# A hybrid encoder layer: sixteen modulation units each moved behind the next W_in block

## The edit

Units 8 to 23 keep their order, and each is made one W_in block later: unit 8 stands behind the transposes that follow blocks 0 and 1 (at n = 1) instead of ahead of them, unit 9 behind block 2, and so on; unit 15 stands behind block 8, unit 22 and then unit 23 behind block 15. The wait for the drained bank moves with unit 16, from behind block 8 to behind block 9. VectorE's `mod_rows(1, dve_row)` moves from the end of the v stage to the first step of the p stage, behind the split of block 9's low weights and the copy of the last transposed v columns. SP's code is not changed; its loads wait for the count of units that have been made.

```
+            def mod_unit_at(k):
+                pe.wait_ge(s_m[k % 2], 16 * (k // 2 + 1))
+                mod_unit(modraw[:, k % 2, :, :], k % KC)
...
-                pe.wait_ge(s_m[n % 2], 16 * (n // 2 + 1))
-                mod_unit(modraw[:, n % 2, :, :], n)
+                if n:
+                    mod_unit_at(n - 1)
...
-                pe.wait_ge(s_m[n % 2], 16 * (5 + n // 2))
-                if n == 0:
+                if n == 1:
                     pe.wait_ge(dve_row, 1)
-                mod_unit(modraw[:, n % 2, :, :], n)
+                mod_unit_at(7 + n)
+                if n == 7:
+                    mod_unit_at(15)
...
-            mod_rows(1, dve_row)
...
                 if n == 0:
                     v_rows(7)
+                    mod_rows(1, dve_row)
```

## The program it belongs to

```
mod = silu(c) @ w_mod + b_mod                  # six rows of 1024 for each request
shift1, scale1, gate1, shift2, scale2, gate2 = mod
h = LN(x) * (1 + scale1) + shift1
z = h @ W_in -> [u | v | p | gate_A | gate_B]  # 1024 x 5120
A = gelu(u) * (W_s LN(gelu(v)) + b)
B = pool_scale * W_g(meanpool_w(p) - p)        # w = 2, 4, 8, 16
t = (sig(g_A) * A W_a + sig(g_B) * B W_b) W_out
x = LN(alpha * x + gate1 * t)
h = LN(x) * (1 + scale2) + shift2
f = MoE(h)                                     # 32 experts, top 1 group of 4, top 2 experts
y = LN(alpha * x + gate2 * f)
```

## Where the time went without the edit

| | us |
|---|---|
| median of 3 runs | 971.19 |
| lowest and highest run | 966.35, 971.86 |
| span of the profiled execution | 969.2 |
| PE busy in it | 917.5 (95%) |
| DVE busy | 382.5 (39%) |
| ACT busy | 244.7 (25%) |
| POOL busy | 113.2 (12%) |

### Its profile

How to read it: one execution, slowest core, us unless ns; L and a number is a source line. 1 busy time by engine, 2 the same in 40 slices (tenths; PEclk the granted TensorE clock), 3 DMA queues, 4 the chain that set the end, 5 groups by cost and what they waited for, 6 DMA issues and landing times.

```text
span 969.2 us, 11484 instructions
## 1 busy us (share of the span) xinstructions
PE 917.5 (95%) x4257; PEld 541.0 (56%) x4257; DVE 382.5 (39%) x666; ACT 244.7 (25%) x357; POOL 113.2 (12%) x142
## 2 busy tenths in 40 slices
PE   3789999999999999999999999999997999999994
PEld 2467776888888888787444444434443443444331
DVE  4522434456344236798632232223232221332135
ACT  2422233442233235445410111001010110111024
POOL 2120257100001100000000000000000000000031
PEclk9799999999999999999999999999999999999997
DMA  9984763346455822908999999999999799999964
GB/s 369 340 273 168 260 217 132 130 174 254 180 190 172 226 87 87 296 8 336 389 389 417 430 423 429 427 427 426 426 427 426 292 429 425 428 427 426 422 270 141
DMA packets 47509, 295.51 MB, mean 305 GB/s; under 512 B 5046, under 2 KB 7190, under 8 KB 32082
## 3 DMA queue, kind: packets, MB, share of 16 engines
q1 hardware_dynamic: 37216, 263.99, 67.4%
q0 software_dynamic: 9616, 29.02, 9.1%
q10 hardware_dynamic: 610, 1.66, 0.5%
HBM read 275.81 MB, written 23.09 MB: 308 GB/s over the span
## 4 chain that ended last, share of the span: by engine, by line
PE 85%; DVE 3%; ACT 3%; issue 2%; DMA 2%; SPq 2%; DVEq 0%; ACTq 0%
PE bank L609 83%; DMA modraw<-in_w_mod 2%; PE bank L880 2%; SPq L382 2%; ACT x_rows L1110 2%; DVE wo_lo L1680 0%; PE bank L666 0%; DVE y_second L2087 0%; DVE y_second L2100 0%; ACT w_hi L1110 0%; PE bank L898 0%; DVE bank L2095 0%; DVE yout L1975 0%; DVE g_a L1697 0%; DVE res L1740 0%
## 5 line engine op out<-in xcount | busy, mean ns | idle before, releaser
L609 PE MATMUL bank<-up_w,x_t 128*64 128x512 f32 x512 | 225.0, 592 | 0.0
L609 PE MATMUL bank<-gate_w,x_t 128*64 128x512 f32 x512 | 225.0, 592 | 0.0
L609 PEld LDWEIGHTS bank<-gate_w,x_t 128*64 128x64 f32 x512 | 70.1, 137 | 143.1 <-issue 143.1
L609 PE MATMUL bank<-h_hi,w_hi 128*128 128x512 f32 x320 | 126.8, 396 | 1.6 <-ACT h_hi L1144 1.6
L609 PE MATMUL bank<-h_hi,w_lo 128*128 128x512 f32 x320 | 126.6, 396 | 0.0
L609 PE MATMUL bank<-h_lo,w_hi 128*128 128x512 f32 x320 | 125.2, 399 | 0.0
L609 PE MATMUL bank<-down_w,hid_t 128*64 128x512 f32 x512 | 118.8, 606 | 6.0 <-issue 5.1
L1344 ACT ACTIVATE sg_hid<-bank 64x512 f32<-64x512 f32 x33 | 19.6, 593 | 350.3 <-PE bank L609 350.3
L1957 DVE TENSOR_TENSOR sg_hid<-bank,sg_hid 64x512 f32<-64x512 f32 x32 | 22.2, 695 | 201.6 <-ACT sg_hid L1344 201.5
L1515 DVE TENSOR_TENSOR w_lo<-raw,w_hi 128x1024 fp32r<-128x1024 f32 x56 | 68.7, 1228 | 78.7 <-ACT w_hi L1110 78.6
L581 POOL DMA_INDIRECT round_y<-yout,store_row x31 | 31.3, 1009 | 487.1 <-DVE yout L1975 460.8
(11 more groups left out here) (319 smaller groups left out, 1107.8 us busy)
## 6 DMA issues: line engine op xcount, KB each, us to landing
down_w<-in_w_exp_down SPq DMA_DIRECT2D x32, 2048.0 KB, 17.9
gate_w<-in_w_exp_gate SPq DMA_DIRECT2D x30, 2048.0 KB, 15.8
up_w<-in_w_exp_up SPq DMA_DIRECT2D x30, 2048.0 KB, 20.4
modraw<-in_w_mod SPq DMA_DIRECT2D x24, 1024.0 KB, 8.2
raw<-in_w_in SPq DMA_DIRECT2D x9, 2048.0 KB, 9.7
round_y<-zrow POOLq DMA_DIRECT2D x6, 2048.0 KB, 7.7
raw<-in_w_branch_b SPq DMA_DIRECT2D x2, 2048.0 KB, 9.4
raw<-in_w_branch_a SPq DMA_DIRECT2D x2, 2048.0 KB, 10.5
```

The costliest lines, as they stand in the source:

```text
L609: return pe.matmul(out, lhsT, rhs, start=start, stop=stop, skip_group_check=True)
```

## Measured

Run time went down by 0.56%.

The changed kernel takes 964.96 us in the median (12 runs) against 970.36 for the kernel before in the same comparison (12 runs); the ratio is 0.9944, 95% interval 0.9927 to 0.9961. That is 5.4 us less (3.8 to 7.1), faster by 0.6%, inside one per cent. The forecast was 966.9, a gain of 4.3 from a median of 971.19 over three runs; of the 1.94 us between 966.9 and 964.96, 0.83 is that starting median and 1.1 the gain. The profiled span went from 969.2 to 964.6.

The account below looks back on a forecast made before the run. TensorE (PE) was taken to set the time, 83% of the span being matmul work. The 2.71 us wait plus 1.41 and 0.17 of slow clock make 4.29; 971.19 - 4.3 = 966.9 us, range 962.0 to 971.5.

Parts of the forecast that it names:

- The stall on unit 10: PE waits 2.71 us for unit 10's load ahead of block 3; wait and slow clock behind it go, together 4.29 us.
- the slow stretch: Low granted clock behind the wait: 1.41 us lost in block 3 and 0.17 in unit 10, claimed to go with it.
- the sum: The 2.71 us wait plus slow clock in block 3 (1.41) and unit 10 (0.17): 4.29 us less in all.
- The other loads and VectorE's addition at nothing: Other modulation loads, W_in loads behind them and VectorE's later addition of the second group of rows: each claimed to cost zero.
- 2.8 was worked out: Cover of unit 10's load after the change: landing at 64.7, wanted at 67.5, 2.8 us of room.
- A whole block and more (over 7 us): Time claimed for a modulation load issued at a unit's end until its own unit, against 4.7 us per late load.
- The 0.38 us of cover at block 2: Block 2 would start at 54.28, its low weights end at 53.90: 0.38 us left, overrun at most some tenths.
- What stays: The 1.04 us wait ahead of the third pooled product, near block 15, was claimed to stay.
- Rival A: The clock part is absent in timed runs or comes back behind another wait: only 2.71 goes, 968.5 us; chance 0.12.
- Rival B: Unit 10's load still lands after PE arrives, taking over 13.2 us; at 15.9 the time is 971.2; chance 0.05.
- Rival C: Slower: unit 23 waits for its load behind block 15; at worst 11.7 us slower, 982.9; chance 0.03.
- Rival D: The gain is real but varying waits of the expert stage outweigh it: about 971 us; chance 0.08.

Follow-up runs that it names:

- filled_wait: The kernel before with ten extra 128x512 matmuls, results unused, ahead of unit 10 to keep PE at work during the wait; ratio 0.9967 to before.
- first_half: The changed kernel with only units 8 to 15 moved a block later, units 16 to 23 and VectorE's reading as before; ratio 0.9931 to before.
- before_again: The kernel before, unchanged, profiled a second time; 342.98 us from the first piece behind block 1 to W_out, against 343.13.
- second_half: The kernel before with only units 16 to 23 and VectorE's reading of the second group of rows moved a block later; ratio 1.0006 to before.
- after_again: The changed kernel once more, unchanged, for a second profile; ratio 0.9940 to the kernel before.
- pool_loads_later: The kernel before with POOL's eight parameter loads held back until block 2 is done, units not moved; ratio 0.9938 to before.
- both: The changed kernel with POOL's eight parameter loads also held back until block 2 is done; ratio 0.9938 to the kernel before.
- two_blocks_later: The changed kernel with the units one block later still, units 21, 22 and 23 all behind block 15; ratio 1.0011 to the kernel before.

## Afterwards

### Why the prediction was right, step by step

- *The stall on unit 10*: right, cause and size. The removed wait and the slow stretch are shown apart (filled_wait), and the first half of the change holds all of it (first_half). The 4.29 of the sum is 4.57 in the length of the profiled pair. 0.14 of the difference is the second of the two units behind block 15, which takes 0.86 us instead of 1.00 (159.63 to 161.49 for both); the other 0.14 was not followed.
- *The size over many runs*: 5.4 (3.8 to 7.1) instead of 4.3, the term that came out small, though the interval holds 4.3. The sum took one execution's wait for the wait. From unit 10 to unit 11 PE takes 7.10 us in the changed kernel (66.88 to 73.98), 8.69 in the profile of before (64.17 to 72.86), 8.70 in before_again (62.24 to 70.94) and 9.70 in second_half (64.60 to 74.30), and with the idle filled 7.11 (64.58 to 71.69). With the waits, the loss is 2.71 + 1.59 = 4.3, 2.58 + 1.60 = 4.2 and 4.04 + 2.60 = 6.6. A median gain of 5.4 lies among these; that it is their mean was not shown. The other kernels without the stall (after_again, first_half, pool_loads_later, both) gained 0.60% to 0.69%, 5.8 to 6.7 us, so the loss in the execution that the sum was read from may be smaller than the usual one; no run shows it.
- *The other loads and VectorE's addition at nothing*: right; second_half moves just these and is at 1.0006. Unit 10's own load took 9.2 us in the changed kernel (issued at 53.79), so it had 3.9 us of room before 66.88, where 2.8 was worked out. "A whole block and more (over 7 us)" for the other loads was read too short, on the safe side: there are two blocks between most units and the one that releases their load.
- *The 0.38 us of cover at block 2*: it held (no wait there), though with 0.25 left: the low weights ended at 52.18 + 1.23 = 53.41, block 2 started at 53.66. two_blocks_later shows what is behind it: 0.78 of idle when unit 8 goes too.
- *What stays*: the 1.04 us on the pooled differences stayed, 1.03.
- *Rival A (no clock part)*: wrong here; every profile with the wait of 2.6 us or more has the slow stretch. The Trainium skill (page "TensorE: Matmul & The Clock Gate", section on the clock gate as the warmup mystery) says that the number of slow matmuls differs between runs of the same kernel, and ties it to the moment of the kernel's start. The traces agree for the first blocks: from 39.0 to 44.4 the granted clock was 0.50 and 0.69 in the two executions of the kernel before. Behind the wait these two lost 1.59 and 1.60 us, nearly the same, and no such loss came near zero. The loss does not follow from the wait's length alone: 4.04 us cost 2.60 behind it (second_half), 4.11 cost 1.69 (two_blocks_later, 1.47 + 0.22). *Rival B* needed a landing of 13.2 us; the longest seen for unit 10 was 11.63. *Rival C* is real but one block further on. *Rival D* did not decide: the runs spread, but the medians moved.

### What to carry to other kernels

With two buffers, a prefetch has only the work between the consumer two places back and its own consumer to land in. A row that is regular in the program need not be regular in time: here it was one block for one unit and two blocks for most others. So look in the trace for the one consumer that stands closer behind its release than the transfer takes under the load of that moment. Moving the consumers costs nothing as long as the end of the row still has room; one step further and the wait comes back at the other end. An idle of PE can cost twice, once as the wait and once as the slow matmuls behind it: here those of 2.6 us and more did, those of 1.36 us and less didn't.

### What the runs showed of the hardware

- Idles of PE of 0.78, 1.03 and 1.36 us left the granted clock at 1.00. Those of 2.58 and 2.71 us were followed by matmuls at the lower level, 1.6 us lost behind each; one of 4.04 us by 2.6 us lost (granted clock 0.50 from 64.6 to 69.6), one of 4.11 us by 1.7 us lost (0.61 from 165.5 to 169.5).
- A 1 MB load took 4.7 us with nearly nothing beside it, 5.2 us as unit 10's with POOL's loads held back, 9.2 to 11.6 us as unit 10's beside POOL's eight loads on the other queue, and 14.4 us beside those and a 2 MB load of W_in.
- Up to 44 us the code of all these kernels is the same on every engine, and yet the mean granted clock from 39.0 to 44.4 lay between 0.50 (before) and 0.84 (both), and the end of block 1 between 52.70 and 50.08 in the same two. So two profiles can differ by 2.6 us ahead of the first unit that was moved. The rows of before and of both:

```profile
39.00:44.40 5.40, 5.30 (x13) 4.13 (x14) 5.37 (x11) 4.88 (x9) 2.57 (x5) 0.50 1.04 415
```

```profile
39.00:44.40 5.40, 5.40 (x21) 4.36 (x20) 5.37 (x12) 3.60 (x6) 1.02 (x2) 0.84 1.04 416
```
